# Deeper loads of the projection's tiles, own squares on TensorE and other engines for the low parts, in a one-layer hybrid attention block

## The diff under test

It has four parts.

1. Rows' tiles get 4 buffers (NXW) in place of 3, and one is asked for at each Q step, just ahead of its weight tile.
2. GpSimd no longer adds the own and neighbouring rows' squares. ScalarE writes them into 5 buffers (NSQ, placed elsewhere in SBUF), and TensorE sums each over the partitions by three matmuls with a column of ones at the end of every Q step, accumulating in bank 5. The table's line, which used banks 5 to 7 once and bank 5 once, is now made in two halves in banks 6 and 7. GpSimd still adds the squares of the 16 streamed tiles of the IK stage.
3. GpSimd makes the low parts of 17 O tiles, those whose split falls on a step of `CHOOSE_AT`, where it made 37; VectorE makes the other 39. The loads of O 0 to O 4 are issued after step S 2 (`AHEAD_AT`) instead of at their own places.
4. Places move: S 0 to S 3 now follow IK 7, 9, 10 and 12 (each with its q), the mask's last step (`chosen`) goes from O 48 to MK 1's step (M0 + 2), the turn of the A keys from O 50 to O 52, that of the A queries from O 53 to O 54, the second gate product from O 51 to O 50, and the values of attention C's second half from T 10 to T 11, its y from T 12 to T 13.

```diff
@@ -80,7 +80,7 @@
             out.append(("q", 0))
-        if k >= 6 and k % 2 == 0 and early < S_EARLY:
+        if k in (7, 9, 10, 12):
             out += [("q", early + 1), ("S", early)]
@@ -109,7 +109,8 @@
-NRAW, NW, NX, NRING, NMT = 5, 4, 3, 12, 4
+NRAW, NW, NX, NXW, NRING, NMT = 5, 4, 3, 4, 12, 4
+NSQ = 5
 WARM = 10
@@ -156,7 +157,10 @@
 CHOOSE_AT = [AT["S", S_INDEX + r // 4] if r % 4 == 3 else AT["O", GROUP_END[r // 4] - GROUP[r // 4] + 2 * (r % 4)] for r in range(ROUNDS)]
-BY_POOL = [KIND[t] == "O" and PLAN[TILES[t]][1] % 3 > 0 for t in range(len(TILES))]
+BY_POOL = [SPLIT[t] and KIND[t] == "O" and split_step(t) in CHOOSE_AT for t in range(len(TILES))]
+
+AHEAD_AT = AT["S", S_EARLY - 2]
+AHEAD = [TILE[AT["O", i]] for i in range(NRAW)]
 POOL_LOWS, DVE_LOWS = [0], [0]
@@ -180,17 +184,17 @@
 C_T_AT = [T0 + 4, T0 + 7]
-C_V_AT = [T0 + 6, T0 + 10]
-C_Y_AT = [T0 + 8, T0 + 12]
+C_V_AT = [T0 + 6, T0 + 11]
+C_Y_AT = [T0 + 8, T0 + 13]
 B_S_AT = [T0 + 2, T0 + 5]
...
 CQ_AT = M0 + 1
-KZ_AT, AQ_AT = AT["O", 50], AT["O", 53]
+KZ_AT, AQ_AT = AT["O", 52], AT["O", 54]
 SCORE_AT = [AT["S", S_EARLY]] + [AT["q", S_EARLY + 1 + h] for h in range(1, IH)]
...
 TURN_AT = [AT["q", S_EARLY + 3], AT["q", S_EARLY + 4]]
-CHOSEN_AT = AT["O", GROUP_END[-1]]
+CHOSEN_AT = M0 + 2
 MASK_MOVE_AT = AT["MK", 10]
@@ -204,7 +208,7 @@
 GATE_AT = [AT["O", 33], AT["O", 49]]
-SILU_AT = [AT["O", 36], AT["O", 51]]
+SILU_AT = [AT["O", 36], AT["O", 50]]
 PAIR_END = [AT["O", KT * (p + 1) - 1] + 1 for p in range(3)] + [M0]
...
@@ -432,6 +434,7 @@
         one_hot_s = at("one_hot_s", [32, LINE], F32, RH + 24 * KB)
+        wsq = at("wsq", [P, NSQ, 384], F32, RH + 16 * KB)
         line = at("line", [32, LINE], F32, RL + 24 * KB)
@@ -460,9 +463,7 @@
         A = take(9 * KB)
-        xw_raw = at("xw_raw", [P, NX, 384], F32, A)
-        wsq = at("wsq", [P, 2, 384], F32, A + 4608)
-        wsq_sum = at("wsq_sum", [P, 384], F32, A + 7680)
+        xw_raw = at("xw_raw", [P, NXW, 384], F32, A)
         q_hi = at("q_hi", [P, 2, 512], F32R, A)
@@ -598,10 +599,10 @@
             def xw_tile(k):
-                if k >= NX:
-                    sp.wait_ge(s.xw_low, 2 * (k - NX) + 2)
-                    sp.wait_ge(s.wsq_done, k - NX + 1)
-                sp.dma_start(xw_raw[:, k % NX, :], xwT[k]).then_inc(s.xw_loaded[k % NX], 16)
+                if k >= NXW:
+                    sp.wait_ge(s.xw_low, 2 * (k - NXW) + 2)
+                    sp.wait_ge(s.wsq_done, k - NXW + 1)
+                sp.dma_start(xw_raw[:, k % NXW, :], xwT[k]).then_inc(s.xw_loaded[k % NXW], 16)
@@ -612,16 +613,16 @@
-            sent = 0
             for n, (kind, i) in enumerate(PLAN):
                 if kind == "Q":
-                    while sent < min(KT, i + 1 + i // 3):
-                        xw_tile(sent)
-                        sent += 1
+                    xw_tile(i)
                 if kind == "IK" and i > 0:
                     x_tile(i)
-                if n in TILE:
+                if n in TILE and TILE[n] not in AHEAD:
                     tile(TILE[n])
+                if n == AHEAD_AT:
+                    for t in AHEAD:
+                        tile(t)
                 if kind == "IK" and i == 0:
@@ -716,20 +717,12 @@
-            def xw_add(k):
-                pool.wait_ge(s.wsq_done, k + 1)
-                if k >= 2:
-                    pool.wait_ge(s.wsq_added, k - 1)
-                pool.tensor_tensor(wsq_sum[:, :], wsq_sum[:, :], wsq[:, k % 2, :], ALU.add).then_inc(s.wsq_added, 1)
-
             def x_add(k):
...
-            for k in range(1, KT):
-                xw_add(k)
             for k in range(1, KT):
@@ -752,16 +745,15 @@
             def xw_high(k):
-                act.wait_ge(s.xw_loaded[k % NX], 16 * (k // NX) + 16)
+                act.wait_ge(s.xw_loaded[k % NXW], 16 * (k // NXW) + 16)
                 g = gT[:, k:k + 1]
-                act.activation(own_hi[:, k, :], xw_raw[:, k % NX, 0:P], ACT.Copy, scale=g).then_inc(s.xw_high, 1)
-                act.activation(win_hi[:, k, :], xw_raw[:, k % NX, P:384], ACT.Copy, scale=g).then_inc(s.xw_high, 1)
+                act.activation(own_hi[:, k, :], xw_raw[:, k % NXW, 0:P], ACT.Copy, scale=g).then_inc(s.xw_high, 1)
+                act.activation(win_hi[:, k, :], xw_raw[:, k % NXW, P:384], ACT.Copy, scale=g).then_inc(s.xw_high, 1)
             def xw_square(k):
-                if k >= 3:
-                    act.wait_ge(s.wsq_added, k - 2)
-                dst = wsq_sum[:, :] if k == 0 else wsq[:, k % 2, :]
-                act.activation(dst, xw_raw[:, k % NX, :], ACT.Square).then_inc(s.wsq_done, 1)
+                if k >= NSQ:
+                    act.wait_ge(s.w_used, AT["Q", k - NSQ] + 1)
+                act.activation(wsq[:, k % NSQ, :], xw_raw[:, k % NXW, :], ACT.Square).then_inc(s.wsq_done, 1)
@@ -809,7 +801,6 @@
                     act.wait_ge(s.xw_low, 2 * KT)
-                    act.wait_ge(s.w_summed, 1)
                 if k >= 2:
@@ -844,10 +835,12 @@
                     if n == LINE_AT[0]:
-                        for c, b in enumerate((5, 6, 7)):
-                            last = act.activation(line[:, 512 * c:512 * c + 512], bank[b][0:32, :], ACT.Copy)
+                        for c in range(2):
+                            last = act.activation(line[:, 512 * c:512 * c + 512], bank[6 + c][0:32, :], ACT.Copy)
                     else:
-                        last = act.activation(line[:, 1536:LINE], bank[5][0:32, 0:LINE - 1536], ACT.Copy)
+                        for c in range(2):
+                            a, z = 1024 + 512 * c, min(1536 + 512 * c, LINE)
+                            last = act.activation(line[:, a:z], bank[6 + c][0:32, 0:z - a], ACT.Copy)
                     last.then_inc(s.line_ready, 1)
...
@@ -1177,7 +1170,7 @@
                 if n == AT["Q", KT - 1]:
-                    dve.wait_ge(s.w_summed, 1)
+                    dve.wait_ge(s.w_used, AT["Q", KT - 1] + 1)
                     dve.tensor_scalar(wms[:, :], bank[5][:, 0:3], 1.0 / D, EPS, ALU.mult, ALU.add).then_inc(s.wms_done, 1)
@@ -1448,11 +1441,18 @@
                 for c, rows in enumerate(groups):
-                    last = three([bank[2 + c][:, 0:256]], *rows, [hi], [lo], start, stop)
+                    three([bank[2 + c][:, 0:256]], *rows, [hi], [lo], start, stop)
+                pe.wait_ge(s.wsq_done, k + 1)
+                if k == 0:
+                    pe.wait_ge(s.ident_ready, 2)
+                for b in range(3):
+                    last = pe.matmul(bank[5][:, b:b + 1], wsq[:, k % NSQ, P * b:P * b + P], ones[:, 0:1], start=start and b == 0, stop=stop and b == 2)
                 return last
...
                 pe.wait_ge(s.x_low, k + 1)
+                if k == 0:
+                    pe.wait_ge(s.line_ready, 2)
                 w = ikw[:, k, :, :].rearrange("p a b -> p (a b)")
@@ -1591,25 +1591,22 @@
                     pe.wait_ge(s.bq_ready, 1)
+                    pe.wait_ge(s.wms_done, 1)
                     turn(bank[5], [bq[:, P * c:P * c + P] for c in range(4)], s.q_turned)
...
                     turn(bank[2], [iq_dup[:, h, :, :].rearrange("p a b -> p (a b)") for h in range(IH)], s.iq_turned)
-                if n == AT["Q", KT - 1]:
-                    pe.wait_ge(s.wsq_added, KT - 1)
-                    pe.wait_ge(s.line_ready, 2)
-                    pe.wait_ge(s.ident_ready, 2)
-                    for b in range(3):
-                        last = pe.matmul(bank[5][:, b:b + 1], wsq_sum[:, P * b:P * b + P], ones[:, 0:1], start=True, stop=True)
-                    last.then_inc(s.w_summed, 1)
                 if n == LINE_AT[0]:
                     pe.wait_ge(s.table_loaded, 32)
-                    for c, b in enumerate((5, 6, 7)):
-                        last = pe.matmul(bank[b][0:32, :], rel_s[:, :], one_hot_s[:, 512 * c:512 * c + 512], start=True, stop=True)
+                    for c in range(2):
+                        last = pe.matmul(bank[6 + c][0:32, :], rel_s[:, :], one_hot_s[:, 512 * c:512 * c + 512], start=True, stop=True)
                     last.then_inc(s.line_done, 1)
...
                     pe.wait_ge(s.line_ready, 1)
-                    pe.matmul(bank[5][0:32, 0:LINE - 1536], rel_s[:, :], one_hot_s[:, 1536:LINE], start=True, stop=True).then_inc(s.line_done, 1)
+                    for c in range(2):
+                        a, z = 1024 + 512 * c, min(1536 + 512 * c, LINE)
+                        last = pe.matmul(bank[6 + c][0:32, 0:z - a], rel_s[:, :], one_hot_s[:, a:z], start=True, stop=True)
+                    last.then_inc(s.line_done, 1)
                 if n == SUMS_AT:
```

More of the change, by code:

```diff
@@ L247, in __init__ @@
         self.wsq_done = sem("wsq_done")
-        self.wsq_added = sem("wsq_added")
-        self.w_summed = sem("w_summed")
         self.wms_done = sem("wms_done")
@@ L376, in __init__ @@
         self.x_loaded = [sem(f"x_loaded{i}") for i in range(NX)]
-        self.xw_loaded = [sem(f"xw_loaded{i}") for i in range(NX)]
```

(5 more changed lines are left out.)

## The computation

```python
hn = rms_norm(h, g_norm[layer])
proj = hn @ w_in[layer]
(aq, ak, av, bq, bk, bv, iq, ik, iw, cq, gate) = jnp.split(proj, split_points, axis=-1)
oa = sliding_window_sink_attention(aq, ak, av, sinks, rel_bias)         # 16 heads, window of chunks
ob = indexed_sparse_attention(bq, bk, bv, iq, ik, iw, rel_bias)         # scores, top 256 keys, attention
oc = memory_cross_attention(cq, mk, mv)                                 # 256 memory tokens
y = jnp.concatenate([oa, ob, oc], axis=-1) * jax.nn.silu(gate)
h = h + y @ w_out[layer]
return rms_norm(h, g_final)
```

## Where the time went without the edit

| what | value |
|---|---|
| median of 3 runs | 558.6 us (536.38 to 569.54) |
| the profiled execution | 534.96 us |
| its span on the slowest core (core 3) | 533.2 us |
| the spans of the 8 cores | 517.7 to 533.2 us |
| TensorE busy with matmuls | 439.4 us (82%) |
| VectorE busy | 363.5 us (68%) |
| ScalarE busy | 287.9 us (54%) |
| GpSimd busy | 170.0 us (32%) |
| moved by DMA | 106.06 MB, mean 199 GB/s |

### One profiled run, no edit

How to read it: one execution, slowest core, us unless ns; L and a number is a source line. 1 busy time by engine, 2 the same in 40 slices (tenths; PEclk the granted TensorE clock), 3 DMA queues, 4 the chain that set the end, 5 groups by cost and what they waited for, 6 DMA issues and landing times. The chain is left out here.

```text
span 533.2 us, 6940 instructions; the slowest of 8 cores (517.7 to 533.2 us)
## 1 busy us (share of the span) xinstructions
PE 439.4 (82%) x2536; PEld 376.2 (71%) x2536; DVE 363.5 (68%) x574; ACT 287.9 (54%) x448; POOL 170.0 (32%) x79
## 2 busy tenths in 40 slices
PE   5593458589869989977859768999999799999893
PEld 5573448379656878754738557998988689999772
DVE  2464249889523999889998979656788765542465
ACT  4563239687335555455854638555557765432353
POOL 0322015699503677555585931000400000000000
PEclk8798758599897999999999979999999899999897
DMA  6652366466854589999856828665267689563932
GB/s 180 180 155 93 108 195 218 155 220 172 208 202 164 161 262 298 268 271 258 268 171 222 269 69 287 191 204 163 91 193 239 181 247 358 204 198 119 299 135 79
DMA packets 39491, 106.06 MB, mean 199 GB/s; under 512 B 5090, under 2 KB 14578, under 8 KB 39458
## 3 DMA queue, kind: packets, MB, share of 16 engines
q1 hardware_dynamic: 38738, 103.51, 62.0%
q10 hardware_dynamic: 720, 2.11, 1.6%
HBM read 103.85 MB, written 3.39 MB: 201 GB/s over the span
## 5 line engine op out<-in xcount | busy, mean ns | idle before, releaser
L793 ACT ACTIVATE w_hi<-w_raw 128x1024 fp32r<-128x1024 f32 (+1 forms) x136 | 143.2, 1058 | 139.9 <-DMA w_raw<-w_stream 81.4
L1088 DVE TENSOR_TENSOR w_lo<-w_raw,w_hi 128x1024 fp32r<-128x1024 f32 (+1 forms) x99 | 131.2, 1328 | 104.2 <-ACT w_hi L793 104.1
L716 POOL TENSOR_TENSOR w_lo<-w_raw,w_hi 128x1024 fp32r<-128x1024 f32 x37 | 95.9, 2606 | 81.2 <-ACT w_hi L793 81.1
L1412 PE MATMUL bank<-w_hi,own_hi 128*128 128x512 f32 (+1 forms) x160 | 60.0, 424 | 50.0 <-DVE w_lo L1088 39.8
L1412 PEld LDWEIGHTS bank<-w_hi,own_hi 128*128 128x128 f32 x160 | 31.7, 210 | 64.6 <-issue 35.1
L1414 PE MATMUL bank<-w_lo,own_hi 128*128 128x512 f32 (+1 forms) x160 | 56.6, 403 | 0.0
L1416 PE MATMUL bank<-w_hi,own_lo 128*128 128x512 f32 (+1 forms) x160 | 56.4, 402 | 0.0
L729 POOL TENSOR_TENSOR xsq_sum<-xsq_sum,xsq 128x1024 f32<-128x1024 f32 x15 | 44.7, 2979 | 11.9 <-ACT xsq L783 10.1
L1078 DVE SCALAR_TENSOR_TENSOR hn_lo<-x_raw,gT,hn_hi 128x1024 fp32r<-128x1024 f32 x16 | 38.4, 2418 | 4.7 <-ACT hn_hi L777 4.7
L1412 PE MATMUL bank<-PTB_hi,w_hi 128*128 128x256 f32 (+1 forms) x128 | 38.6, 302 | 2.3 <-DVE UT L1365 2.3
L1412 PE MATMUL bank<-q_hi,hn_hi 128*128 128x256 f32 (+2 forms) x128 | 39.5, 309 | 0.0
(11 more groups left out here) (244 smaller groups left out, 979.5 us busy)
## 6 DMA issues: line engine op xcount, KB each, us to landing
w_raw<-w_stream SPq DMA_DIRECT2D x105, 512.0 KB, 5.1
w_raw<-w_stream SPq DMA_DIRECT2D x16, 514.0 KB, 6.1
x_raw<-x_turned SPq DMA_DIRECT2D x16, 512.0 KB, 4.4
w_raw<-x_rows SPq DMA_DIRECT2D x16, 512.0 KB, 6.6
wk_raw<-w_stream SPq DMA_DIRECT2D x16, 256.0 KB, 5.4
xw_raw<-x_near_turned SPq DMA_DIRECT2D x16, 192.0 KB, 3.4
xn_raw<-mem_rows ACTq DMA_DIRECT2D x4, 512.0 KB, 7.2
memT_raw<-mem_turned SPq DMA_DIRECT2D x16, 128.0 KB, 3.5
```

Source lines behind the costliest of these rows:

```text
L716: pool.tensor_tensor(w_lo[:, ring_of(t), 0:w], raw_of(t, 0, w), w_hi[:, ring_of(t), 0:w].bitcast(F32), ALU.subtract)\
L793: act.activation(w_hi[:, ring_of(t), 0:w], raw_of(t, 0, w), ACT.Copy).then_inc(s.w_high, 1)
L1088: dve.tensor_tensor(dst, raw, hi.bitcast(F32), ALU.subtract).then_inc(s.w_low_dve, 1)
L1412: pe.matmul(d, hi, r, start=start, stop=False)
```

## Expected

Serialised loads were taken to bound the Q stage, VectorE and TensorE the choice. Terms -27 - 2 - 7 + 3 - 5 - 2.5 = -40.5 gave 494.5, or 516 at the median's level; middle 505 us, range 484 to 529.

## On the chip

Run time went down by 4.5%.

The changed kernel takes 511.06 us, median of 4 runs (509.8 to 512.35); the kernel before, run beside it, takes 547.49 (534.38 to 569.54). The ratio is **0.955, with an interval of 0.949 to 0.960**: faster by 4.5%. The profiled execution took 510.5 us (534.96 before), so 24.5 us less, where the prediction's sum was 40.5 less. Some executions of any kernel are slower by some per cent, with a lower granted clock on the cores of one die: the medians and ranges here include them (the profiled one of late_ahead is such), the ratios do not, so that the kernel before counts there with 534.38 and 536.38.

The account below looks back on a forecast made before the run.

Parts of the forecast that it names:

- Q stage, -27: Q stage: with three to four load pairs in flight, TensorE bounds at 2.85 us a tile; ends at 63, not 90.2.
- no wait of SP for squares over 2 us: Q stage: a sign that the forecast is right, SP's load queue no longer waiting over 2 us for rows' squares.
- IK stage, -2: IK stage: GpSimd's adds keep the pace, an earlier start gains at most 3.3 us; bounds -4 and +3.
- 5 x 512 KB take 7.3 us at 350 GB/s: IK stage: time for the five O tiles loaded ahead, covered by two x tiles of 3.3 us.
- q 7, -7: At q 7: O 0 loaded ahead removes ScalarE's 4.34 us wait, TensorE's clock saves some 2.5; bounds -4.3 and -9.
- Choice, +3: Choice stage: VectorE makes 31 low parts, not 16; +1.3 from VectorE, +1.7 from TensorE's clock; bounds -3 and +31.
- its term for collisions: Choice stage: VectorE's excess beside GpSimd, 8 us on low parts and as much on the rest, expected to become 5.
- End of the choice, -5: Before the A keys' turn: moved mask and two O tiles save up to 6.7 us, less 1.7; bounds 0 and -7.
- T, -2.5: T steps: attention C's values, which waited 3.61 us for a low part, come one step later; bounds 0 and -3.6.
- the lock takes it back: Rival, choice: VectorE's low parts collide with GpSimd's repeatedly, +31 in place of +3, so 522 (or 545); 10%.
- Loads become the bound: Rival, Q stage: deep queues on eight cores get 189 GB/s, -17 and not -27, so 505 or 527; 10%.
- TensorE loses its upper clock level: Rival, choice: TensorE waits more often for VectorE and runs at the lower level, at worst +38, 573; 5%.

Follow-up runs that it names:

- late_ahead: The changed kernel with the loads of O 0 to O 4 asked for after step IK 15, not after S 2: 516.0 us, ratio 0.952.
- experiment 6: The kernel before with one rows' tile asked for per Q step and four rows' buffers, GpSimd still adding the squares: 506.3 us, ratio 0.943.
- Experiment 9: The kernel before with new load order, four buffers, moved places, GpSimd's old low parts, but no O tile asked for ahead: 499.9 us, ratio 0.926.
- swapped split: As Experiment 9 but O 0 asked for ahead, GpSimd making the 31 low parts at steps without a round, VectorE 17: 499.7 us, ratio 0.927.

## Review

### Why the prediction was partly right

The forecast was 505 us and 511.06 was measured, within the range and faster by over 2%, as forecast. That it lies so near to 505 is in part luck. The sum behind it was 16 us too good, however: -40.5 against -24.5 on the profiled executions. The named 505 hid half of this: it was the middle between the sum at the profiled level, 494.5, and at the level of the median shown, 516. The kernel after ran near 511 in all four runs, the profiled one among them.

- **Q stage, -27: measured -24.4.** Right in mechanism and pace: 2.79 us a tile against 2.85 forecast, TensorE the bound, 225 GB/s; ScalarE still waited 11.3 us in all for loads, but at most 2.6 at once, and behind the first tile TensorE did not feel it. The rest is that tiles 1 and 2 ran at the lower clock level too (5.1 and 4.4 us) on this core, where I counted tile 0 alone. One sign was wrong: I wanted no wait of SP for squares over 2 us; SP waited up to 8.6, and it did not matter. And I booked the sums on TensorE as a plain part of the stage without pricing the other way; experiment 6 shows that they cost 6 us.
- **IK stage, -2: measured +7.0. This is the first step that failed**, its term "5 x 512 KB take 7.3 us at 350 GB/s" with "two tiles of 3.3 us as cover". They took 13.8 us. In part the rate was less: 299 GB/s with all DMA engines busy, the lower of the two in the earlier trace rows, and not the 350 that I took. In part the five did not have the DMA engines to themselves: of the 3.43 MB moved in that time 0.8 were other loads'. And the cover was no cover: the x tile stood in the queue behind all five, and ScalarE idled 12 us for it. Without the block the stage is 47.7 where it was 51.4 as a mean before, so the -2 for its start was right in kind and came to -3.7.
- **q 7, -7: measured -7.5** (35.5 to 28.0 us for q 5 to S 7). Right: O 0 without a DMA wait, `rstd_w` 1.67 us late. Experiment 9 confirms the cause.
- **Choice, +3: measured +12.1. This is the second step that failed**, in its term for collisions. VectorE's work rose by 15 x 1.22 = 18.3 us, about as I had it, and its idle time fell from 8.4 to 1.9 us. What did not come was the fall of the stretching from 16 us to 5. Before, it was 8.0 on low parts and 7.3 on four other operations; after, 15.5, all on low parts (core 7; 10 to 14 on the others with both kinds together, where it was 14 to 16 on all cores before). As a mean it fell by 3 us where 11 were counted on. My reason was that rounds keep 1.22 us beside GpSimd. That is true, and says only that a *round* is not held; the low part behind it is. There were 16 low parts of VectorE against 32 of GpSimd before, 31 against 17 after: the product, a measure of the chances of a meeting, is 512 and 527. That would explain why so little was gained, and the swapped split (17 against 31, again 527) gained nothing either; it is argued and not shown.
- **End of the choice, -5: measured -9.0** on S 15 to O 55, with +0.4 in MK. The mechanism was right and the size off: the moved places give 6.4, as the bound of 6.7 said, and three low parts fewer on GpSimd gave 2.7, where I counted a loss of 1.7 on VectorE.
- **T, -2.5: measured -1.8.** The rest of the kernel changed by -1.3, for which I had no term: TensorE's wait at the last stages differs by that from run to run.

-24.4 + 7.0 - 7.5 + 12.1 - 9.0 + 0.4 - 1.8 - 1.3 = -24.5.

Of the rivals, *the lock takes it back* came true in kind and at a third of its price (9 us more than forecast, not 28). *Loads become the bound* did not in the Q stage; in the IK stage they did, not by the rival's 189 GB/s for the whole queue but by what stood in the queue ahead of the x tile. *TensorE loses its upper clock level* did not in this kernel: 0.91 in the choice. Its price was mis-worked: 106.6 us x 3.99 / 2.13 is 200 us and not 207, so 566 and not 573. Nor do all large bounds but one give the range's 484: all six give 476, and 477 to 482 with one of them left at its middle value. Neither changes the account.

### What to carry to other kernels

When one engine waits for loads while many buffers stand empty, look at the order in which the queue's owner waits: one line here was worth the whole change. Load ahead only the tile that someone waits for, and price a block with all that shares the DMA engines with it and all that is queued behind it. Moving work from GpSimd to VectorE gives no relief from their collisions by itself: count the operations of both kinds that can meet, and read the mean duration of the exposed ones before and after.
